# Moving the output projection of a delta-rule stage into its last head pair, its first projections around the gate products, and the layout of x, taps and head weights to the host

## What was changed

Four things are done.

1. The host lays out x channel-major (`x_columns`), the taps and gains as ready columns (`columns`), and the weights of each attention head pair as one run per partition (`att0_heads`, `att1_heads`). The row transposes and the first transposes of x leave TensorE; DVE and ScalarE only scale `hT` by the norm gain. The first head weights are asked for right behind `x_columns`, and constants, x and the other columns come behind those.
2. In the delta-rule stage the gate products come after two chunks of the first pair's projections and the gate sums after six. Four chunks of the second pair stand ahead of the first `first_inverse`.
3. The output projection accumulates in `wb` in place of `acc` and is cut into 32 pieces (f, t) of two matmuls; `mix` hands 21 of them out inside the last pair, 7 before its `turn_output`, 4 behind it. The last `turn_output` goes to `acc`.
4. The layernorm behind it reads `wb`.

```diff
                 sp.dma_start(pos_i[:], a["positions"].rearrange("a (t p) -> p (a t)", p=P)).then_inc(s_pos, 16)
-            early = where["le"][0]
-            sp.dma_start(cst[:, 0:early], consts[:, 0:early]).then_inc(s_const, 16)
-            sp.dma_start(xres[:], a["x"].rearrange("a (t p) n -> p (a t) n", p=P)).then_inc(s_x, 16)
-
+            sp.dma_start(cols[:, 0, :], a["columns"][:, 0, :]).then_inc(s_cols, 16)
+            sp.dma_start(hT[:], a["x_columns"]).then_inc(s_xT, 16)
+
+            def first_rows():
+                early = where["le"][0]
+                sp.dma_start(cst[:, 0:early], consts[:, 0:early]).then_inc(s_const, 16)
+                sp.dma_start(xres[:], a["x"].rearrange("a (t p) n -> p (a t) n", p=P)).then_inc(s_x, 16)
+                sp.dma_start(cols[:, 1:7, :], a["columns"][:, 1:7, :]).then_inc(s_cols, 16)
+
+            sp.sem_inc(s_trn, 4)
...
-                w = a["w_qkv_a"][0] if l == 0 else a["w_q_b"][0]
+                w = a["att0_heads"] if l == 0 else a["att1_heads"]
                 wo = a["w_o_a"][0] if l == 0 else a["w_o_b"][0]
                 hw = 128 if l == 0 else 256
+                loads, part = (3, 1024) if l == 0 else (4, 896)
 
                 def front(i, s):
-                    dst = w_heads(l, s)
-                    src = w.rearrange("(k p) c -> p k c", p=P)
-                    if l == 0:
-                        for part in range(3):
-                            sp.dma_start(dst[:, :, part * P:(part + 1) * P],
-                                         src[:, :, bass.ds(i * P + part * D, P)])\
-                                .then_inc(g.front_in[s], 16)
-                    else:
-                        kv = a["w_kv_b"].rearrange("(k p) c -> p k c", p=P)
-                        sp.dma_start(dst[:, :, 0:256], src[:, :, bass.ds(i * 256, 256)])\
+                    for n in range(loads):
+                        sp.dma_start(W[:, s, n * part:(n + 1) * part],
+                                     w[bass.ds(i, 1), :, n * part:(n + 1) * part].rearrange("i p n -> p (i n)"))\
                             .then_inc(g.front_in[s], 16)
-                        for c in range(2):
-                            sp.dma_start(dst[:, :, 256 + c * HD:256 + (c + 1) * HD],
-                                         kv[:, :, bass.ds(i * HD, HD)]).then_inc(g.front_in[s], 16)
-                        sp.dma_start(dst[:, :, 384:448], kv[:, :, bass.ds(i * HD + 256, HD)])\
-                            .then_inc(g.front_in[s], 16)
+                    if l == 0 and isinstance(i, int) and i == 0:
+                        first_rows()
...
-            sp.wait_ge(s_rows, 16 * ROW_LOADS)
...
-            pe.wait_ge(s_const, 16)
-            pe.wait_ge(s_rows, ROW_LOADS * 16)
-            for n, r in enumerate(ROW_TILES):
-                ins = pe.transpose(wb[:, n // 4, (n % 4) * 128:(n % 4) * 128 + r], rows[0:r, n, :],
-                                   ident[0:r, 0:r])
-            ins.then_inc(s_cols, 1)
-
             def transpose_norm(c):
 
-                if c == 0:
-                    pe.wait_ge(s_cols, COLS_READY)
-                    pe.wait_ge(s_x, 16)
                 for t in range(TT):
-                    if c:
-                        pe.wait_ge(s_xres, 2 * (c - 1) + t + 1)
+                    pe.wait_ge(s_xres, 2 * (c - 1) + t + 1)
...
-                pe.wait_ge(s_small, 16 * SMALL_LOADS)
-                for t in range(TT):
-                    for k in range(KT):
-                        ins = pe.matmul(acc[:, 0, t * 64:(t + 1) * 64], hT[:, k, t * P:(t + 1) * P], wab[:, k, :],
-                                        start=k == 0, stop=k == KT - 1)
-                ins.then_inc(gd.gates_in, 1)
-                pe.wait_ge(gd.gates_set, 1)
-                for t in range(TT):
-                    for d, m in ((0, const("le")), (1, const("ge"))):
-                        pe.matmul(acc[:, 1, (2 * t + d) * GV:(2 * t + d + 1) * GV], m, gG[:, t, d, :],
-                                  start=True, stop=True)
-                    ins = pe.matmul(acc[:, 1, 64 + t * 32:64 + (t + 1) * 32], ones,
-                                    gG[:, t].rearrange("p d h -> p (d h)"), start=True, stop=True)
-                ins.then_inc(gd.gates_summed, 1)
+
+                def gate_products():
+                    pe.wait_ge(s_small, 16 * SMALL_LOADS)
+                    for t in range(TT):
+                        for k in range(KT):
+                            ins = pe.matmul(acc[:, 0, t * 64:(t + 1) * 64], hT[:, k, t * P:(t + 1) * P],
+                                            wab[:, k, :], start=k == 0, stop=k == KT - 1)
+                    ins.then_inc(gd.gates_in, 1)
+
+                def gate_sums():
+                    pe.wait_ge(gd.gates_set, 1)
+                    for t in range(TT):
+                        for d, m in ((0, const("le")), (1, const("ge"))):
+                            pe.matmul(acc[:, 1, (2 * t + d) * GV:(2 * t + d + 1) * GV], m, gG[:, t, d, :],
+                                      start=True, stop=True)
+                        ins = pe.matmul(acc[:, 1, 64 + t * 32:64 + (t + 1) * 32], ones,
+                                        gG[:, t].rearrange("p d h -> p (d h)"), start=True, stop=True)
+                    ins.then_inc(gd.gates_summed, 1)
...
+                mixed = [(f, t) for f in range(GV) for t in range(TT)]
+
+                def mix(n, least=0):
+
+                    while n and len(mixed) > least:
+                        n -= 1
+                        f, t = mixed.pop(0)
+                        if t == 0:
+                            if f in (0, 2 * GH - 4, 2 * GH - 2):
+                                pe.wait_ge(gd.OT, f // 2 + 2 if f else GH)
+                            if f % 8 == 0:
+                                pe.wait_ge(s_wout[f // 8], 16)
+                        for half in range(2):
+                            ins = pe.matmul(wb[:, 2 * t + half, :], OT[:, f, t * P:(t + 1) * P],
+                                            w_out(f // 8)[:, f % 8, half * 512:(half + 1) * 512],
+                                            start=f == 0, stop=f == GV - 1)
+                        if f == GV - 1 and t == 0:
+                            ins.then_inc(s_acc, 1)
+                        if f % 8 == 7 and t == 1:
+                            ins.then_inc(s_mixed, 1)
+
                 def turn_output(i):
                     pe.wait_ge(gd.on, i + 1)
+                    bank = acc[:, 0, :] if i == GH - 1 else wb[:, 2, :]
                     for v in range(2):
                         for t in range(TT):
-                            ins = pe.transpose(wb[:, 2, (2 * v + t) * P:(2 * v + t + 1) * P], og[:, t, v, :], ident)
+                            ins = pe.transpose(bank[:, (2 * v + t) * P:(2 * v + t + 1) * P], og[:, t, v, :], ident)
                     ins.then_inc(gd.ot, 1)
...
                     def fill(n):
+                        if not more:
+                            mix(min(n, 3), TT * 3)
                         for _ in range(n):
                             if chunks:
                                 proj(i + 1, 1 - s, chunks.pop(0))
@@ -1079,12 +1090,16 @@
                     first_chunks = list(range(early)) if further else []
 
                     def fill_early(n):
+                        if not more:
+                            mix(1, TT * 3)
                         for _ in range(n):
                             if first_chunks:
                                 proj(i + 2, s, first_chunks.pop(0))
 
 
 
+                    if not more:
+                        mix(3)
                     for n in range(len(LEVELS)):
                         for d in range(2):
                             if n == 0:
@@ -1113,7 +1128,7 @@
                                     ins = pe.matmul(half_col(h, d, t, v), GI[h, d, t, v, :],
                                                     YI[h, d, t, v, :], start=True, stop=True)
                             ins.then_inc(gd.yg, 1)
-                        if n == 0:
+                        if n == 0 or not more:
                             fill(1)
...
                         norms(i + 1)
+                    else:
+                        mix(1, TT * 3)
 
                     pe.wait_ge(gd.yev, 11 * (i + 1))
                     pe.wait_ge(gd.yeva, i + 1)
@@ -1145,12 +1162,16 @@
                     if more:
                         decay_sums(i + 1)
                         turn_values(i + 1)
+                    else:
+                        mix(1, TT * 3)
 
                     pe.wait_ge(gd.vdec, i + 1)
                     for t in range(TT):
                         ins = pe.matmul(acc[:, 1, t * T:(t + 1) * T], ktok[:, s, t, :],
                                         vdec[:, t].rearrange("p v c -> p (v c)"), start=True, stop=True)
                     ins.then_inc(gd.s, 1)
+                    if not more:
+                        mix(1, TT * 3)
...
```

(100 more changed lines are left out.)

## The computation

```python
h = rmsnorm(x, attn_norm[l])                      # start of an attention layer
q, k, v = jnp.split(h @ w_qkv_a[l], 3, axis=-1)
...
def _gdn_mixer(x, w_in, conv_w, a_log, dt_bias, norm_w, w_out):
    qkv, z, ab = jnp.split(x @ w_in, [...], axis=-1)
    qkv = jax.nn.silu(_dwconv(qkv, conv_w))
    q, k, v = ...                                 # 8 q/k heads, 16 v heads of 128, q and k l2-normed
    g = -jnp.exp(a_log) * jax.nn.softplus(ab[:, :, 0] + dt_bias)
    beta = jax.nn.sigmoid(ab[:, :, 1])
    o = (_gated_delta_rule(q, k, v, beta[:, :, 0], g[:, :, 0])
         + _rev(_gated_delta_rule(_rev(q), _rev(k), _rev(v), _rev(beta[:, :, 1]), _rev(g[:, :, 1]))))
    o = _rms(o) * norm_w * jax.nn.silu(z.reshape(bsz, seq, GDN_V_HEADS, GDN_HEAD_DIM))
    return o.reshape(bsz, seq, GDN_VAL_WIDTH) @ w_out          # 2048 x 1024

def second_block(...):
    h = _gdn_mixer(x, ...)
    x = _layernorm(DEEPNORM_ALPHA * x + h, ln_g[i, 0], ln_b[i, 0])
    h = _hier_moe(x, ...)
```

## The kernel as it stood

| what | before |
|---|---|
| median of 3 runs | 1641.55 us (1640.46 to 1641.93) |
| the profiled execution: its own time / its span | 1642.48 / 1640.7 us |
| PE (TensorE matmul) busy | 1509.3 us, 92% of the span |
| DVE, ACT, POOL busy | 601.6, 388.0, 108.7 us |
| chain that ended last: share on PE | 86% |
| first PE record (transposes of rows), first projection | 10.99 us, 18.39 us |
| 1216 to 1231 us (the last pair begins): PE busy, granted clock | 8.10 of 15 us, 0.77 |
| 1231 to 1244 us | 11.48 of 13 us, 1.00 |
| 1244 to 1259 us (the last pair ends) | 11.05 of 15 us, 0.66 |
| 1259 to 1316 us (output projection) | 55.84 of 57 us, 1.00 |
| 1350 to 1600 us (experts) | 246.66 of 250 us, 1.00; the DMA engines 0.91 busy |

### Its profile

One profiled execution on the slowest core, in us unless ns is written; L12 is line 12 of the kernel. 1 busy time (PEld: TensorE's weight loads), 2 busy tenths in 40 slices (PEclk: granted clock), 3 DMA queues, 4 the chain that ended last, 5 costly groups with the idle time before them and its releaser, 6 DMA issues.

```text
span 1640.7 us, 24955 instructions
## 1 busy us (share of the span) xinstructions
PE 1509.3 (92%) x9966; PEld 1021.2 (62%) x9971; DVE 601.6 (37%) x1333; ACT 388.0 (24%) x813; POOL 108.7 (7%) x127
## 2 busy tenths in 40 slices
PE   6998999998896999999889999999978959999998
PEld 3554777775664777775768788878866444333333
DVE  2233322223233322222336755676564061111113
ACT  2222312222222322222223223422331011111112
POOL 2000000000000000000121122211210010000001
PEclk9999999999998999999789999999998979999999
DMA  8333444441532344441522202220120257999970
GB/s 242 103 105 114 153 154 153 153 153 56 155 97 77 129 154 153 153 153 36 169 77 79 79 3 77 78 79 31 75 103 2 103 231 321 403 420 420 420 298 26
DMA packets 149225, 245.60 MB, mean 150 GB/s; under 512 B 17082, under 2 KB 124258, under 8 KB 136850
## 3 DMA queue, kind: packets, MB, share of 16 engines
q1 hardware_dynamic: 147696, 241.75, 42.3%
q0 software_dynamic: 752, 2.29, 0.5%
q10 hardware_dynamic: 690, 0.28, 0.1%
HBM read 243.23 MB, written 1.08 MB: 149 GB/s over the span
## 4 chain that ended last, share of the span: by engine, by line
PE 86%; DVE 6%; ACT 4%; issue 2%; DMA 1%; POOL 1%; ACTq 0%; SPq 0%; DVEq 0%; POOLq 0%
PE wb L891 19%; PE acc L910 9%; PE wb L1007 7%; PE wb L1263 7%; PE wb L789 5%; PE wb L1012 4%; PE acc L867 4%; PE wb L1300 3%; PE acc L1286 3%; PE acc L1208 3%; PE acc L1108 2%; PE acc L1113 2%; PE acc L1100 2%; PE acc L1378 2%; PE wb L792 1%
## 5 line engine op out<-in xcount | busy, mean ns | idle before, releaser
L891 PE MATMUL wb<-hT,W 128*128 128x256 f32 x1408 | 308.0, 379 | 0.6 <-DVE hT L1791 0.6
L891 PEld LDWEIGHTS wb<-hT,W 128*128 128x128 f32 x1408 | 267.4, 190 | 45.1 <-issue 9.6
L910 PE MATMUL acc<-W,work 128*128 128x512 f32 x352 | 154.8, 593 | 2.1 <-DVE work L1879 2.1
L1007 PE MATMUL wb<-hT,W 128*128 128x256 f32 x512 | 122.5, 393 | 0.0
L910 PEld LDWEIGHTS acc<-W,work 128*128 128x128 f32 x352 | 66.7, 190 | 78.4 <-issue 77.4
L1263 PE MATMUL wb<-W,work 128*64 128x512 f32 x512 | 112.7, 592 | 0.0
L1007 PEld LDWEIGHTS wb<-hT,W 128*128 128x128 f32 x512 | 97.5, 196 | 14.1
L1480 ACT ACTIVATE work<-work,cols 128x256 f32<-128x256 f32 x88 | 48.0, 592 | 218.3 <-DVE work L1859 218.2
L1859 DVE TENSOR_TENSOR work<-wb,work 128x512 f32<-128x512 f32 x44 | 30.4, 692 | 166.1 <-PE wb L891 155.9
L789 PE MATMUL wb<-W,hT 128*128 128x384 f32 x256 | 89.8, 501 | 0.8 <-DMA W<-in_w_qkv_a_dram 0.8
L1263 PEld LDWEIGHTS wb<-W,work 128*64 128x64 f32 x512 | 37.1, 137 | 72.0 <-issue 71.9
(11 more groups left out here) (340 smaller groups left out, 1973.9 us busy)
## 6 DMA issues: line engine op xcount, KB each, us to landing
W<-in_experts_gate_up_dram SPq DMA_DIRECT2D x64, 1024.0 KB, 11.6
W<-in_w_up_dram SPq DMA_DIRECT2D x44, 1024.0 KB, 7.6
W<-in_w_down_dram SPq DMA_DIRECT2D x22, 1024.0 KB, 5.0
W<-in_gdn_w_in_dram SPq DMA_DIRECT2D x16, 1024.0 KB, 9.4
wide<-in_experts_down_dram SPq DMA_DIRECT2D x16, 1024.0 KB, 12.2
work<-in_experts_down_dram SPq DMA_DIRECT2D x16, 1024.0 KB, 12.5
W<-in_w_qkv_a_dram SPq DMA_DIRECT2D x24, 512.0 KB, 6.5
W<-in_gdn_w_in_dram SPq DMA_DIRECT2D x16, 512.0 KB, 5.3
```

Of the source, the lines that this page charges most:

```text
L891: ins = pe.matmul(wb[:, bank, half * T:(half + 1) * T], w[:, kt, f * P:(f + 1) * P], hT[:, kt, :], start=kt == 0, stop=kt == KT - 1)
L910: ins = pe.matmul(all_acc[2 * t + n], aT[:, s, f, t * P:(t + 1) * P], w_down(s)[:, f, n * 512:(n + 1) * 512], start=False, stop=False, ski ...
L1007: ins = pe.matmul(wb[:, tile // 2, tile % 2 * T:(tile % 2 + 1) * T], w[:, k, tile % 2 * P:(tile % 2 + 1) * P], hT[:, k, :], start=k == 0, ...
```

## Timing with the edit

Change in run time: -1.2%.

The changed kernel takes 1619.68 us as the median of 4 runs (1619.35 to 1620.66), beside 1641.01 us for the kernel before (4 runs). The ratio is 0.9876, with a 95% interval of 0.9864 to 0.9888. It is faster by 21.3 us, where 32 us had been forecast.

A forecast was written before the change was run, and what follows sets the result against it. The prediction took TensorE to bound the kernel in all places that change (92% busy), so the gain is idle and slow-clock time removed. Its terms 7 + 3 + 12 + 10 = 32 us gave 1609.5 us, range 1600 to 1619.

The forecast's parts named there:

- the cost of 13 of the 32 pieces: Last pair, early pieces: all 21 pieces were to fill gaps and keep the clock up; no cost was subtracted for early ones.
- Start of the kernel: First projection: x in columns and three weight loads, asked for at once, land at about 11 us; minus 7 us.
- Second attention stage: The 6.51 us wait for scattered key and value weights and the slow matmuls behind it shrink; minus 3 us.
- Start of the delta-rule stage: Projections fill the 4.10 and 4.59 us waits, gate products run warm, small waits go too; minus 12 us.
- gate products behind warm matmuls: Delta-rule start: the 7.06 us of gate products, which came after a pause, were expected to take about half.
- Last pair and output projection: 21 pieces fill the last pair's gaps and keep the clock up; minus 10 us.
- Such a wait was in the sum, with 1 us: Last pair: 1 us deducted from the gain for waiting on the evacuation of the pair before.
- these pieces hide little: Last pair: the pieces between the doubling levels were said to hide little; no size given.
- the 11 (6 of idle time and 5 of clock): Last pair: about 6 us of idle and 5 of clock gained, before deducting 1 for a wait.
- Behind the stage: Experts after the delta-rule stage: stay bound by TensorE and begin earlier by the same amount, no further gain.
- a lower clock throughout the experts: Expert stage rival: 246.66 us at 1.00 grows by 37 us at 0.87, about 1646 us; chance of slower 0.02.

## Looking back

### Why the change gained 21.3 us where 32 us had been forecast

The gain comes from waits and slow-clock time taken from TensorE in three places: 7.3 us at the start of the kernel, 10.1 us at the start of the delta-rule stage and 6.3 us in its last pair. The other stretches together give back 1.9 us, which makes the 21.8 us of the two traces. Direction and places were forecast rightly, but the sum was 10.7 us too large. Two of its steps failed outright: it put the cost of 13 of the 32 pieces of the output projection (two matmuls each), those that come early in the last pair, at nothing, and they took 3.7 us back; and it laid a wait at the second attention stage to the layout of the weights, which was worth 0.3 us there and not 3. At the start of the delta-rule stage it also missed 1.9 us, mainly for the new waits that the moved work left.

**Start of the kernel: forecast 7 us, measured 7.27.** The prediction put the landing of x in columns and the first weights at about 11 us; the first projection starts at 11.12 us and started at 18.39. It now waits for nothing but this transfer. The table by stretches of the changed kernel (granted clock, DMA share and GB/s are the last three) shows the DMA engines full:

```profile
4.00:6.00 2.00, 0.00 (x0) 0.00 (x0) 0.00 (x0) 0.00 (x0) 0.00 (x0) 1.00 1.00 385
...
8.00:10.00 2.00, 0.00 (x0) 0.00 (x0) 0.62 (x2) 1.99 (x5) 0.00 (x0) 1.00 1.01 414
```

The Trainium skill's page "DMA: Bandwidth & Descriptors", section "Specifications", gives 435 GB/s as the ceiling of the fabric and about 358 GB/s as a limit of the memory for one core; the rows, 385 and 414 GB/s with one core at work, stay below the first and go past the second.

**Second attention stage: forecast 3 us, measured 0.3. This step failed.** The prediction laid the 6.51 us wait to the scattered form of the key and value weights. With the strided loads put back into the changed kernel the wait was 6.46 us against 5.87, and the stretch from the stage's start to its first head transposes 0.3 us longer. The weights are asked for only when the stage before frees the slot, at 397.9 us, and PE is free for them 2.4 us later. With every other load held back the awaited 1.84 MB still took 7.6 us from request to use. Neither layout nor sharing set this wait, then. What is left is the amount and the latency of the loads; no run varied either, so that is argued and not shown.

**Start of the delta-rule stage: forecast 12 us, measured 10.1.** With the new order of gate products, gate sums and chunks alone the kernel before took 1631.03 us beside 1640.79. The forecast added up the waits of 4.10 us (for the gates) and 4.59 us (ahead of the first inverse) and about 3.5 us for gate products behind warm matmuls. Waits and time of the gate products did go (7.06 to 3.68 us). What was missed is that the moved work had covered something. The gate products had run while the first pair's weights were landing; with a projection chunk ahead of them PE waits 2.60 us for those weights, and the chunk then runs slowly in their stead (its first 16 records take 6.53 us, the next 32 take 7.12). With the gate products put first again the stretch up to the gate sums took 23.51 us against 23.12: the term "gate products behind warm matmuls" was worth nothing, since whichever of the two came first after the pause ran slowly. Then the projections finish before DVE has the convolution taps done, and the wait ahead of the norm sums rises from 1.30 to 3.88 us. In the timelines without PE, first of the kernel before, then of the changed one:

```profile
810.26 3.98 DVE L1954 SCALAR_TENSOR_TENSOR mixer<-wb,cols,mixer 128x254 f32<-128x254 f32 x8 [6.92 <-ACT mixer L1522]
```

```profile
801.43 0.23 DVE L1948 TENSOR_TENSOR gK<-acc,gC 128x64 f32<-128x64 f32 x1 [5.42 <-ACT gE L1525]
...
802.71 3.99 DVE L1964 SCALAR_TENSOR_TENSOR mixer<-wb,cols,mixer 128x254 f32<-128x254 f32 x8 [0.31 <-ACT mixer L1532]
...
810.19 2.03 DVE L1964 SCALAR_TENSOR_TENSOR mixer<-wb,cols,mixer 128x254 f32<-128x254 f32 x4
812.14 0.42 DVE L1974 SCALAR_TENSOR_TENSOR mixer<-mixer 128x256 f32<-128x256 f32 x1
...
813.05 0.62 ACT L1569 ACTIVATE mixer<-mixer 128x512 f32<-128x512 f32 x1
```

DVE is at the convolution from 802.71 to 812.5 us nearly without a pause, ScalarE's squares stand behind it, and PE has been idle since 809.9. PE no longer bounds that stretch. The late gate sums have a part in this: DVE's program has the whole gate work ahead of the taps, so in the changed kernel DVE stands idle for 5.42 us for ScalarE's work on the sums and then begins the taps at once, where in the kernel before the gates were done early and DVE waited 6.92 us for projections. No run moved the taps ahead of the gates.

That the stage came within 1.9 us of its forecast is in part luck. Up to the norm sums 7.6 us had been forecast and 3.5 were gained (42.35 to 38.86 us from the transposes of x). The norm block then took 1.0 us more, at a mean clock of 0.81. From there to the first doubling level 4.59 us had been forecast and 7.7 were gained (19.64 to 11.95 us): without the wait the first inverse took 1.15 us and not 1.97, and the six chunks about it 10.8 us and not 12.84, which was in no term.

**Last pair and output projection: forecast 10 us, measured 6.3.** This is the largest single miss, 3.7 us. The mechanism named was right for the end of the pair: pieces of the output projection fill the gaps and keep the clock up. There the granted clock was 0.66, eight records of the state product took 3.78 us, and they take 1.89 us now. The step that failed is the cost of the 13 pieces laid before that end, 3 at the pair's beginning and 10 between its doubling levels, which the sum had at nothing. With these 13 left out of the changed kernel, so that only the 8 pieces behind the doubling levels stand inside the pair, the stretch from the last but one turning of an output to the layernorm's transposes took 86.6 us against 90.2 in the change and 96.5 before: the whole 10 us. The end's clock was 1.00 there too, so the early pieces are not needed for it. Rows of the tables by stretches (the number behind the window is its length, then the busy time of PE; the third from the end is the granted clock) show the end of the pair in the kernel before, then the first three pieces, the doubling levels and the end of the pair in the changed one:

```profile
1242.00:1259.00 17.00, 12.41 (x76) 9.56 (x76) 6.00 (x11) 0.97 (x2) 0.00 (x0) 0.70 0.00 1
```

```profile
1208.00:1216.00 8.00, 7.40 (x12) 3.13 (x12) 0.00 (x0) 0.55 (x1) 0.03 (x1) 0.65 0.00 0
1216.00:1250.00 34.00, 34.00 (x520) 21.36 (x519) 13.06 (x32) 0.00 (x0) 0.00 (x0) 1.00 0.01 2
1250.00:1273.00 23.00, 23.00 (x113) 13.40 (x112) 5.50 (x10) 0.97 (x2) 0.00 (x0) 1.00 0.47 183
```

That run shows the 3.7 us as a whole. How it divides is read from its trace and the changed kernel's, with a piece at 1.72 us as in the undisturbed projection (20 pieces in 34.34 us):

- The first three come right behind a 6.74 us pause of PE, at a granted clock of 0.65. They take 7.84 us where 5.15 would do: 2.7 us. Without them it is the 64 x 64 matmuls of the first level that stand in the slow stretch, and they lose less by it: 3.96 us against 3.13 for the next level, 0.8 us.
- PE waits 0.69 us for ScalarE to bring the last but one output to `OT`. Such a wait was in the sum, with 1 us.
- A doubling level with two pieces takes 6.92 us, one without takes 3.13 to 3.16, and the two pieces are worth 3.43: 0.3 us more per level, 1.7 us for five. Behind the last level they fill 0.65 us of idle time. The bare levels have next to no idle time to fill (PE busy 16.43 of 17 us, the slow start included). The prediction did say that these pieces hide little; that they cost was not in its sum.

Together 2.7 - 0.8 + 0.7 + 1.7 - 0.65 = 3.7 us. The 10.0 us without the 13 pieces stand against the 11 (6 of idle time and 5 of clock) that the sum had before its deduction of 1 for that wait, which does not come early in that kernel. The largest pause of the pair, 6.75 us ahead of the last but one turning of an output, is in all these kernels (6.74 us after the change), as the pieces stand behind it.

The Trainium skill's page "TensorE: Matmul & The Clock Gate", section "What's actually happening", has two states of the clock, 1.2 and 2.4 GHz, set by how busy the engine has recently been. The rows agree: the eight records take 3.78 us or 1.89, the gate products 7.06 or 3.68, and the slow ones follow pauses.

**Behind the stage: forecast nothing, measured 1.28 us lost.** The experts stay bound by TensorE and begin earlier, as the prediction said, and the rival that it named, a lower clock throughout the experts, did not come. Over 250 us of the experts the granted clock is 1.00 before and after. But the router's matmuls just ahead of them run at half clock throughout: the granted clock is 0.50 from 1300 to 1308 us, where it was 0.78 from 1323 to 1329 in the kernel before. Timeline of PE, first before, then after:

```profile
1323.65 4.56 PE L1221 MATMUL acc<-wr,hT 128*128 128x36 f32 x32
```

```profile
1300.57 7.04 PE L1234 MATMUL acc<-wr,hT 128*128 128x36 f32 x32
```

A wait behind them takes most of that up (9.29 us before, 7.14 after), and the gather matmuls lose another 1.0 us (8.83 to 9.85 us). The router took 7.04 us in all six kernels with the projection in pieces, also where nothing but the pieces was changed, and 4.61 us where only the order at the start of the delta-rule stage was. So it follows from the pieces or from the banks they use. Which of the two it is, and why the clock comes back later, is open. The pairs of the delta-rule stage between its start and its last pair lost another 0.5 us, which was not followed either.

In sum the misses are 2.7 us at the second attention stage, 1.9 at the delta-rule stage's start, 3.7 in the last pair, 1.3 behind it and 0.5 in the pairs between, 10.1 us in all. The start of the kernel gave 0.3 us more than forecast and the rest of the attention and feed-forward stages took 0.4 us more, which makes the 10.2 us that the two traces fall short of 32.

### What to carry to other kernels

Before work is moved out of a place, look at what else it was covering: gate products that ran while weights landed left a 2.60 us wait behind, and of the clock term nothing was left, because the first work after the pause was slow whichever it was. Put filler only where the engine is idle in the rows: 8 pieces in the gaps gave 10 us, and 13 more, right behind a pause and in a stretch that was already busy, took 3.7 back. Before the layout of a load is changed for the sake of a wait, compare the time from request to use with what its size needs at the rate seen: 1.84 MB at some 400 GB/s are 4.6 of the 7.6 us here, an estimate from this trace, and the layout moved the whole by 0.3.

### What the runs showed of the hardware that was not expected

- With 8 pieces in the gaps, and none before them, the granted clock was 1.00 to the end of the last pair, where it had been 0.70.
- Loads of short strided runs were hardly slower than contiguous ones when several were in flight: at the second attention stage 6.46 us of wait against 5.87, although the engines moved 244 GB/s between 402 and 404 us and 363 with the contiguous ones.
- Holding back every other load sped the awaited 1.84 MB up by only 0.65 us, although the DMA engines were full, at 363 to 402 GB/s from 400 to 406 us, while all ran together.
